# Last stage of a two-block kernel computed by token, its projection weights split early, and the order of banks and first loads changed

### What is the reference?

```python
# first_block: x (1, 512, 1024)
f = _swiglu(_rmsnorm(h, ffn1_pre_g[i]), ffn1_w_gate[i], ffn1_w_up[i], ffn1_w_down[i])
h = h + 0.5 * _rmsnorm(f, ffn1_post_g[i])
...
gate = jax.nn.sigmoid(_rmsnorm(h, ple_pre_g[i]) @ ple_w_gate[i])
e = p[i] @ ple_w_proj[i]
h = h + _rmsnorm(gate * e, ple_post_g[i])
# second_block
xn = _rmsnorm_2(h, norm_mix[i])
u = xn @ w_in[i]
...
h = h + jnp.concatenate([y_a, y_b, y_c], axis=-1) @ w_out[i]
gate = jax.nn.sigmoid((h @ w_ple_gate[i]).astype(jnp.float32)).astype(h.dtype)
h = h + gate * (p[i] @ w_ple_proj[i])
return _rmsnorm_2(h, norm_final)
```

### What was edited?

The last stage is rewritten by token. During the first gate group the residual is transposed to token rows (four transposes in each of eight places between its matmuls) and copied to `f`; gates and projections come out by token, so that gate times projection is added to `f`, squares are summed along a row by ScalarE's accumulator, and the final gain is a broadcast row `grow` loaded ahead. The two projection units stand ahead of the second gate group and are split into buffers of their own (`lhi`, `llo`). The second half runs token block by token block: gates of blocks 0 and 1, their projections, then block 2, then block 3, whose projection is made in two halves of 256 columns. Each block is normed and stored when it is ready. Besides, both `out2` groups take their banks in the order 1, 2, 3, 0, and VectorE's additions and splits there are interleaved; at the start the first weight unit is split ahead of the later columns of x, the transposes of columns 4 and 5 come one place later, and 16 matmuls of the identity (`fill`) are put before and between the first transposes; after the group `vg` the evictions come ahead of the split of a later unit; in the stage `p4` ScalarE norms the full row, where VectorE did half.

```diff
--- before.py
+++ after.py
...
+        lhi = at("lhi", [128, 2, 1024], F32R, ah_o)
+        llo = at("llo", [128, 2, 1024], F32R, al_o)
+        grow = at("grow", [128, 1024], F32, bh_o)
...
@@ -335,7 +338,7 @@
         tile_no = {(name, m): i for i, (name, m, n) in enumerate(tiles_in)}
         wout2 = A["w_out_2"][0]
         out2_k = [0, 1, 2, 3, 5, 6, 7, 4]
-        OUT2_ORDER = ((1, 2, 3, 0), (0, 1, 2, 3))
...
@@ -355,11 +358,19 @@
             add_units(("out2", c), wout_pieces(c * 512), KD, 512, OUT2_ORDER[c][-1])
         for c in range(2):
             halves("pg2", A["w_ple_gate_2"][0], KD, 0, (c,))
-            halves("pp2", A["w_ple_proj_2"][0], 2, 0, (c,))
+            if c == 0:
+                halves("pp2", A["w_ple_proj_2"][0], 2)
+        LAST = [plan["pp2", c][0] for c in range(2)]
         def read_of(n):
-            return (acc_done, end_of[n]) if n in end_of else (unit_read, n)
+            return (w_lo, n) if n in LAST else (acc_done, end_of[n]) if n in end_of else (unit_read, n)
+
+        def parts_of(n):
+
+            if n in LAST:
+                return lhi[:, LAST.index(n), :], llo[:, LAST.index(n), :]
+            return whi[:, n % SLOTS, :], wlo[:, n % SLOTS, :]
...
@@ -454,6 +465,10 @@
             return X[k // 2][:, (k % 2) * 256:(k % 2) * 256 + 256]
         ss0, ss1, bias0, rpost = (post[:, 4 * n:4 * n + 4] for n in range(4))
+
+        def kept(i, c):
+
+            return (stored if i % 2 else taken, ("h", i, c))
...
@@ -515,7 +530,7 @@
                         pe.wait_ge(h_done, (BOUNDARY[st], 2 * b + 1, 0))
                     for k in (2 * b, 2 * b + 1):
                         for i in (2 * half, 2 * half + 1):
-                            pe.wait_ge(normed_dve if b > 1 else normed_act, (st, i))
+                            pe.wait_ge(normed_dve if b > 1 and st != "p4" else normed_act, (st, i))
...
@@ -610,21 +620,30 @@
                         g_free[:] = [[(taken if hf == 0 else f_scaled, (name, hf, c, i))] for i in range(4)]
+            def fill(n):
+                for _ in range(n):
+                    pe.matmul(G[3][:, 0:128], ident[:, :], ident[:, :], True, True)
+
             pe.wait_ge(const, "ident")
+            fill(2)
             pe.wait_ge(g_in, "g")
             pe.transpose(X[2][:, 0:8], rows[0:8, :], ident[0:8, 0:8]).then_inc(*prep_mm.event("g"))
-            for k in range(4):
-                turn(k)
+            fill(4)
+            turn(0)
+            turn(1)
+            fill(10)
+            turn(2)
+            turn(3)
             def rest():
                 turn(6)
                 turn(7)
             hooks = pre_hooks("s0")
-            hooks[0, 0] = lambda: (turn(4), turn(5))
+            hooks[0, 1] = lambda: (turn(4), turn(5))
             hooks[2, 1] = rest
             background.append(prepare())
-            ffn("ffn1", XT["x0"], "p1", hooks, (3,))
+            ffn("ffn1", XT["x0"], "p1", hooks, (1,))
             for c in range(2):
...
@@ -966,33 +985,65 @@
                 g_free[:] = [[(h_done, ("x5", 4 * c + m))] for m in range(4)]
             drain(background)
-            gemm(("pg2", 0), XT["x5"], 4, pumps=(1, 3))
-            g_free[:] = [[(activated, ("pg2", m))] for m in range(4)]
-            gemm(("pp2", 0), PT["p2"], 4, pumps=(3,))
-            g_free[:] = [[(mixed, ("pg2", m))] for m in range(4)]
-
-            def sums():
-                pe.wait_ge(summed, ("fin", 3))
-                pe.wait_ge(exp_done, (PAIRS - 1, 1))
-                total("fin", "acc", columns(acts[0]), True)
-            gemm(("pg2", 1), XT["x5"], 4, pumps=(1, 3), hooks={(6, 0): sums})
-            g_free[:] = [[(activated, ("pg2", 4 + m))] for m in range(4)]
-            gemm(("pp2", 1), PT["p2"], 4, pumps=(3,))
-            post_sums("fin")
-
-
-            banks = [(X[1], None), (X[2], None), (X[3], None)] + [(G[i], (mixed, ("pg2", 4 + i))) for i in range(4)]
-            for n in range(8):
-                hf, i = n // 4, n % 4
-                bank, free = banks[n % 7]
-                if n == 7:
-                    pe.wait_ge(activated, ("out", 0))
-                elif free:
-                    pe.wait_ge(*free)
+
+            def to_token(i, c):
+
+                if c:
+                    pe.wait_ge(*kept(i, 0))
+                elif i < 2:
+                    pe.wait_ge(exp_done, (PAIRS - 1, 1))
+                elif i == 2:
+                    pe.wait_ge(pt_act, (PAIRS - 1, 0))
+                else:
+                    pe.wait_ge(scaled, ("p2", 1))
                 for j in range(4):
-                    pe.wait_ge(f_scaled, ("out", 4 * hf + j))
-                    t = pe.transpose(bank[:, j * 128:(j + 1) * 128], fs[4 * hf + j][:, i * 128:(i + 1) * 128], ident[:, :])
-                t.then_inc(*turned.event(("out", n)))
+                    pe.wait_ge(h_done, ("x5", 4 * c + j))
+                    t = pe.transpose(X[i][:, j * 128:(j + 1) * 128], hs[4 * c + j][:, i * 128:(i + 1) * 128], ident[:, :])
+                t.then_inc(*turned.event(("h", i, c)))
+
+            gemm(("pg2", 0), XT["x5"], 4, by_token=True,
+                 hooks={(2 + 4 * c, i): lambda i=i, c=c: to_token(i, c) for c in range(2) for i in range(4)})
+            g_free[:] = [[(activated, ("pg2", 0, i))] for i in range(4)]
+            gemm(("pp2", 0), PT["p2"], 4, by_token=True)
+
+            def gates(blocks_):
+                first = plan["pg2", 1][0]
+                for u in range(4):
+                    n = first + u
+                    pe.wait_ge(w_lo, n)
+                    for i in blocks_:
+                        if u == 0:
+                            pe.wait_ge(mixed, ("pg2", 0, i))
+                        for kk in range(2):
+                            hi, lo, _ = XT["x5"][2 * u + kk]
+                            wv = [w[:, kk * 512:(kk + 1) * 512] for w in parts_of(n)]
+                            for wi, xv in ((0, hi), (1, hi), (0, lo)):
+                                t = pe.matmul(G[i][:, :], xv[:, i * 128:(i + 1) * 128], wv[wi],
+                                              u == 0 and kk == 0 and wi == 0 and xv is hi, u == 3 and kk == 1 and xv is lo)
+                        if u == 3:
+                            t.then_inc(*acc_done.event((("pg2", 1), i)))
+
+            def embedded(i, bank, c0, c1, key):
+
+                pe.wait_ge(w_lo, LAST[1])
+                pe.wait_ge(*kept(i, 1))
+                for kk in range(2):
+                    hi, lo, _ = PT["p2"][kk]
+                    wv = [w[:, kk * 512 + c0:kk * 512 + c1] for w in parts_of(LAST[1])]
+                    for wi, xv in ((0, hi), (1, hi), (0, lo)):
+                        t = pe.matmul(bank[:, c0:c1], xv[:, i * 128:(i + 1) * 128], wv[wi],
+                                      kk == 0 and wi == 0 and xv is hi, kk == 1 and xv is lo)
+                t.then_inc(*acc_done.event((("pp2", 1), key)))
+
+            gates((0, 1))
+            embedded(0, X[0], 0, 512, 0)
+            embedded(1, X[1], 0, 512, 1)
+            gates((2,))
+            embedded(2, X[2], 0, 512, 2)
+            gates((3,))
+            embedded(3, X[3], 0, 256, 3)
+            pe.wait_ge(mixed, ("pg2", 1, 0))
+            embedded(3, X[0], 256, 512, 4)
         def scalar(act):
             background = []
...
@@ -1005,7 +1056,9 @@
                 act.wait_ge(raw_in[n % SLOTS], n)
                 if n >= SLOTS:
                     act.wait_ge(*read_of(n - SLOTS))
-                act.activation(whi[:, n % SLOTS, 0:size], raw[:, n % SLOTS, 0:size], ACT.Copy).then_inc(*w_hi.event(n))
+                if n == LAST[0]:
+                    act.wait_ge(acc_done, (("out2", 1), OUT2_ORDER[1][-1]))
+                act.activation(parts_of(n)[0][:, 0:size], raw[:, n % SLOTS, 0:size], ACT.Copy).then_inc(*w_hi.event(n))
             def ahead(n):
                 while split["n"] <= min(n + split["reach"], len(units) - 1):
...
@@ -1034,7 +1087,8 @@
             def norm_f(st, i):
                 act.wait_ge(r_done, (st, i))
-                act.activation(ft(i, 0), ft(i, 0), ACT.Copy, scale=rpost[:, i:i + 1]).then_inc(*normed_act.event((st, i)))
+                of = ftok[:, i, :] if st == "p4" else ft(i, 0)
+                act.activation(of, of, ACT.Copy, scale=rpost[:, i:i + 1]).then_inc(*normed_act.event((st, i)))
             def cross(st, pre, gain, head, factor):
...
@@ -1160,10 +1202,12 @@
                 cross(post, pre, gain, head, factor)
-            for k in range(4):
-                start_hi(k)
-                if k in (1, 3):
-                    split_hi()
+            start_hi(0)
+            split_hi()
+            start_hi(1)
+            start_hi(2)
+            start_hi(3)
+            split_hi()
             def first_tiles(k):
...
@@ -1431,9 +1475,12 @@
                 act.wait_ge(acc_done, (("vg",), i))
                 act.activation(vnt[:, i, 128:256], G[i][:, 0:128], ACT.Copy, scale=rtok[:, i:i + 1]).then_inc(*taken.event(("vg", i)))
```

(269 more changed lines are left out.)

### What does the profiler show before the change?

How to read it: one execution, slowest core, us unless ns; L and a number is a source line. 1 busy time by engine, 2 the same in 40 slices (tenths; PEclk the granted TensorE clock), 3 DMA queues, 4 the chain that set the end, 5 groups by cost and what they waited for, 6 DMA issues and landing times.

```text
span 1606.1 us, 19183 instructions
## 1 busy us (share of the span) xinstructions
PE 1579.2 (98%) x7902; PEld 1284.5 (80%) x7902; DVE 745.8 (46%) x1099; ACT 586.6 (37%) x932; POOL 170.5 (11%) x169
## 2 busy tenths in 40 slices
PE   7999999999999999999999999999999999999998
PEld 6778888888888777888888888888878776777787
DVE  5444223446545443444744323443663555566454
ACT  4323223236432233334522222323672432444333
POOL 2311001101013400110111000110111000001100
PEclk9999999999999999999999999999999999999999
DMA  4432333323332322333233233332225321211331
GB/s 144 133 93 92 104 93 94 103 92 92 92 90 82 104 79 79 93 113 97 79 92 104 94 93 104 92 98 86 95 83 125 83 53 41 53 44 50 96 101 66
DMA packets 123608, 144.61 MB, mean 90 GB/s; under 512 B 18769, under 2 KB 86497, under 8 KB 123521
## 3 DMA queue, kind: packets, MB, share of 16 engines
q1 hardware_dynamic: 122096, 138.57, 28.7%
q0 software_dynamic: 1424, 4.82, 1.2%
HBM read 141.26 MB, written 2.10 MB: 89 GB/s over the span
## 4 chain that ended last, share of the span: by engine, by line
PE 93%; DVE 3%; ACT 1%; issue 1%; DMA 1%; SPq 0%; DVEq 0%; ACTq 0%
PE G L57 86%; PE X L57 5%; PE X L60 2%; PE G L60 1%; DVE h L69 1%; DVE wlo L69 0%; DMA f<-in_x_dram 0%; DVE tmp_t L69 0%; DVE xl L72 0%; DMA raw<-in_w_in_dram 0%; DVE f L69 0%; ACT sq_t L63 0%; ACT whi L63 0%; ACT xh L63 0%; DVE h L72 0%
## 5 line engine op out<-in xcount | busy, mean ns | idle before, releaser
L69 DVE TENSOR_TENSOR wlo<-raw,whi 128x1024 fp32r<-128x1024 f32 (+2 forms) x261 | 315.2, 1216 | 505.1 <-ACT whi L63 504.7
L57 PE MATMUL G<-xh,whi 128*128 128x512 f32 (+1 forms) x1256 | 496.5, 395 | 5.9 <-DVE act_t L69 3.0
L57 PE MATMUL G<-xl,whi 128*128 128x512 f32 (+1 forms) x1256 | 487.1, 388 | 0.8 <-DVE xl L72 0.8
L57 PE MATMUL G<-xh,wlo 128*128 128x512 f32 (+1 forms) x1256 | 486.3, 387 | 0.0
L63 ACT ACTIVATE whi<-raw 128x1024 fp32r<-128x1024 f32 (+2 forms) x261 | 268.3, 1038 | 471.4 <-DMA raw<-in_ffn_w_up_dram 152.4
L57 PEld LDWEIGHTS G<-xh,whi 128*128 128x128 f32 x1256 | 236.2, 188 | 58.7 <-issue 9.5
L57 PEld LDWEIGHTS G<-xl,whi 128*128 128x128 f32 x1256 | 236.1, 188 | 49.9 <-DVE xl L72 1.2
L57 PEld LDWEIGHTS G<-xh,wlo 128*128 128x128 f32 x1256 | 236.4, 188 | 44.4
L69 POOL TENSOR_TENSOR tmp_t<-tmp_t,act_t 128x512 f32<-128x512 f32 x52 | 72.5, 1397 | 590.7 <-DVE tmp_t L69 470.4
L57 PE MATMUL G<-whi,ah 128*128 128x512 f32 x320 | 124.6, 389 | 0.0
L57 PE MATMUL G<-whi,al 128*128 128x512 f32 x320 | 124.5, 389 | 0.0
(11 more groups left out here) (237 smaller groups left out, 1723.0 us busy)
## 6 DMA issues: line engine op xcount, KB each, us to landing
raw<-in_w_in_dram SPq DMA_DIRECT2D x55, 512.0 KB, 3.7
raw<-in_ffn_w_gate_dram SPq DMA_DIRECT2D x88, 256.0 KB, 2.8
raw<-in_ffn_w_up_dram SPq DMA_DIRECT2D x88, 256.0 KB, 3.1
raw<-in_ffn_w_down_dram SPq DMA_DIRECT2D x44, 512.0 KB, 3.7
raw<-in_w_in_dram SPq DMA_DIRECT2D x12, 384.0 KB, 3.2
raw<-in_w_out_a_dram SPq DMA_DIRECT2D x8, 512.0 KB, 3.8
raw<-in_w_out_b_dram SPq DMA_DIRECT2D x8, 512.0 KB, 3.7
raw<-in_w_o_dram SPq DMA_DIRECT2D x8, 512.0 KB, 3.8
```

The costliest lines, as they stand in the source:

```text
L57: return self.e.matmul(out, lhs, rhs, start=start, stop=stop) if self.e else Idle()
L69: return self.e.tensor_tensor(*a) if self.e else Idle()
```

### How fast was the old version?

| | before |
|---|---|
| time, median of 3 (lowest to highest) | 1608.2 us (1607.19 to 1609.42) |
| the profiled execution: its time / its span | 1607.8 us / 1606.1 us |
| PE busy (matmuls) | 1579.2 us, 98% |
| PEld, DVE, ACT, POOL busy | 1284.5, 745.8, 586.6, 170.5 us |
| chain that ended last | PE 93%, DVE 3%, ACT 1%, issue 1%, DMA 1% |
| mean granted TensorE clock | 0.997 of full speed |

### What was predicted before the run?

TensorE, busy for 98% of the span, was taken to bound the kernel. Gains of 4 (last stage), 3.4 (`out2`), 3 (start) and 0.5 (evictions) gave 1608.2 - 11, about 1597; expected 1597.3 us, range 1591.5 to 1602.5.

### Did it help?

New time over old: 0.9881, so faster.

The changed kernel takes 1589.54 us (median of 4, 1588.83 to 1590.61), where the kernel before takes 1608.81 us beside it: a ratio of 0.9881 with a 95% interval of 0.9864 to 0.9899, or 19 us less. The profiled execution took 1588.83 us.

What follows compares the result with a forecast made beforehand.

Steps and rivals of the forecast that it cites:

- the last stage: The kernel's end: shorter tail saves 8.3 us, transposes moved into the first gate group cost some back; net gain 4 us.
- the stage `out2`: Boundary between its two groups: the 2.77 us wait and slow matmuls behind go, about 0.9 us returns; net 3.4 us.
- the start: Before the first projection matmul: splitting first brings it from 12.37 to about 10.6 us, filling keeps TensorE busy; about 3 us.
- a later eviction: The later evictions, place not named: perhaps another 0.5 us gained.
- The background work of the first feed-forward: First feed-forward: the prediction names no term for moving this work and counts no gain for it.
- The middle: Stages between start and `out2`: only the later evictions are priced, at perhaps 0.5 us.
- The transposes: Last stage: 32 move into the first gate group, 2.47 us for 16, some 4.9 us that nothing hides.
- The small matmuls for the sums of squares: Last stage: small matmuls dropped, taking about 0.5 us off the transposes' cost.
- The chain behind the last gate: Last stage, behind block 3's gate: 4.5 to 5 us of work, then a 3.4 us store; 8.3 us in all.
- The feared late weights: Second gate group: weights late behind ScalarE's and VectorE's queues cost 12 us or more, time 1612; slower given 0.03.

### Why the forecast had the way right and the gain too small

The 19 us are several small gains, most of them waits of TensorE that the change removes and the slow matmuls behind them; only a third comes from the new last stage. With the last stage of before put back and all else changed, the kernel took 1596.16 us, which is 12.8 us under the kernel before; the new last stage adds 6.6. The forecast summed 4 for the last stage, 3.4 for the stage `out2`, 3 for the start and 0.5 for a later eviction, 11 in all. Two steps made most of the miss. The background work of the first feed-forward was put at nothing and gave 2.6 us, and the last stage was put at 4 and gave 6.6. The middle (1.7 us short), the start (1.0) and `out2` (0.3) made the rest. What each step came to:

**The last stage was under-sized (4 forecast, 6.6 measured).** The mechanism was the one forecast: the transposes leave the tail and go in between the gate matmuls, and behind the last gate only a short chain is left. The terms were too cautious, all in one direction. The transposes were put at 4.9 us, from a stretch at the end of the old kernel where 16 took 2.47 us one behind the other. That end ran partly at the low clock: the granted clock was 0.50 from 1596 to 1599 us and 0.81 from 1599 to 1602, and twelve transposes there took even 2.80 us. So the row was dearer than transposes at full clock. In the new place four of them delay the next gate matmul by 0.46 us, eight times, so 3.7 us: the timeline of the changed kernel has a group's start and the matmul behind it as

```profile
1529.17 0.39 PE L57 MATMUL G<-whi,xl 128*128 128x512 f32 x1
1529.40 0.60 PE L60 MATMUL X<-ident,h 128*128 128x128 f32 x4
1529.75 0.48 PE L57 MATMUL G<-whi,xh 128*128 128x512 f32 x1
```

where 1529.40 to 1529.75 is the group, and another 0.1 us goes at the matmul behind. The small matmuls for the sums of squares, dropped with the old stage, were put at 0.5 us. They and a short wait beside them took 1.4: the old stage's gates and projections began at 1534.89 us and their last projection matmul ended at 1590.84, 55.95 us for 240 matmuls that need 54.5 at 0.227 each. The chain behind the last gate was put at 8.3 us and took 7.7, from 1579.43 to the end at 1587.1. The three misses are 1.2, 0.9 and 0.6 us.

**The tail's chain was read rightly.** The forecast had sigmoid, table load, square, root and scaling behind the last gate at 4.5 to 5 us and then a store of 3.4. ScalarE's part of it in the changed kernel:

```profile
1579.62 0.60 ACT L63 ACTIVATE act_t<-G 128x512 f32<-128x512 f32 x1 [0.75 <-PE G L57]
1580.24 1.28 ACT L63 ACT_TABLE_LOAD   x1
1582.70 0.29 ACT L63 ACTIVATE post<-post 128x1 f32<-128x1 f32 x1
1583.23 0.72 ACT L63 ACTIVATE f<-f,post 128x512 f32<-128x512 f32 x1 [0.23 <-DVE post L81]
```

The last gate's sigmoid, the load of the table for the root, the root and the scaling stand one behind the other. The last scaling (VectorE's, beside the last row) ends at 1583.98, 4.6 us behind the gate, and the span ends 3.1 us later, with the last store.

**In `out2` the sum came out and the cause was not named (3.4 forecast, 3.7 measured).** The forecast let the wait of 2.77 us at the boundary between the two groups go and gave back 0.9 us at the next one. It spoke of the order in which the banks are taken and not of VectorE's interleaved work. With the order alone changed, the kernel took the time of before (ratio 1.0002), and a wait of 2.72 us stood at the next boundary, so by the reason that the forecast gave its number would not have come out. With VectorE's additions and splits interleaved and the old order kept, the wait was 0.87 us and the kernel 3.1 us faster. In the kernel before, VectorE stood still for the high part from ScalarE between a bank's addition and its low part, so its additions came every 2.0 us, while TensorE fills a bank in 1.36. The order decides at which boundary the remaining wait of 0.8 to 0.9 us stands; the interleaving makes it small.

**The start was slightly under-sized (3 forecast, 4.0 measured).** The first projection matmul moved from 12.37 to 9.76 us, 0.8 earlier than forecast; the transposes ahead of it ran at full pace. Taking the 16 filling matmuls out cost about 2 us (1591.74 against 1589.54), and the trace showed the slow pace: eight transposes in 1.97 us instead of 1.06. That trace is still 1.9 us ahead of the kernel before at 37 us, which is left for splitting the first weights earlier and the rest of the new start; no run has that alone. The Trainium skill, "TensorE: Matmul & The Clock Gate", section "What's actually happening", has an idle TensorE at 1.2 GHz and a busy one at 2.4; the durations agree, as behind the first matmul those of the kernel before start 0.43 us apart and those of the changed kernel 0.23 to 0.24.

**The background work of the first feed-forward was not priced at all (0 forecast, 2.6 measured in the trace).** In the diff this is one number, `ffn(..., (3,))` become `(1,)`: copies, masks and small transposes that other stages need are done behind the second tile of a weight unit and no longer behind the fourth. Moved alone, they made the kernel before 3.4 us faster (1.9 to 4.8), and TensorE's wait on `act_t` fell from 3.0 to 0.6 us. In the kernel before, a background transpose came behind TensorE's last matmul of a group, and VectorE stood idle for 2.74 us at the copy that waits for it, before it evicted the bank that TensorE needed next. The forecast left this part of the diff out, though the wait was a row of the list of waits of before.

**The middle was nearly left out (0.5 forecast, 2.2 measured).** ScalarE's norm of the full row in the stage `p4` and the earlier evictions behind the group `vg` gained 1.8 us in the trace with nothing else changed, and 2.9 (1.3 to 4.5) in time. In the changed kernel they are 0.6 each. Another 0.9 us was gained at 1333 us, where the kernel before has a wait of 0.68 us with no releaser in the profile and the changed one has none. It was 0.13 long in the traces with only the background work or only the middle changed, 0.40 and 0.47 in those with only the order or only the interleaving, and 0.77 in that without the fills, so it varies with parts that do not touch it; what makes it stays open.

**The feared late weights did not come.** The strongest case for a slower kernel, the second gate group's weights arriving late, would show as waits on `wlo` in the last stage. The list of waits of the changed kernel has none.

### What carries over to other kernels?

Where an engine is 98% busy, as here, read the whole list of its waits and hold every line of the diff against it: three waits of one to three microseconds (2.77, 1.32 and 1.07), each ended by a neighbour engine that stood in program order at something else, gave as much here as a rewritten last stage (6.3 us against 6.6 in the traces). The wait at the boundary belonged to the engine that releases it: changing which bank comes first moved the wait, and giving the releaser a shorter chain removed most of it. Background work did harm behind the last tile of a group, just ahead of the next eviction, and none where its consumer had time left. And a row taken as a price should be looked up with its granted clock: the one for the transposes came from a slow stretch.

### What did the hardware show?

A wait of one to three microseconds is sometimes followed by a stretch at the low clock (the granted clock falls from 2.4 to 1.2 GHz) and sometimes not. In windows of 4 us the granted clock, as a mean share of full speed, is the third number from the end: first the kernel before, then that with the middle changed alone.

```profile
90.00:94.00 4.00, 4.00 (x19) 3.34 (x18) 2.64 (x4) 3.16 (x5) 1.90 (x2) 1.00 0.01 2
1510.00:1514.00 4.00, 3.56 (x10) 2.83 (x11) 2.21 (x3) 1.58 (x2) 0.00 (x0) 0.67 0.15 43
```

```profile
90.00:94.00 4.00, 3.99 (x11) 3.13 (x12) 2.91 (x5) 2.62 (x5) 2.53 (x2) 0.57 0.15 50
1511.00:1515.00 4.00, 3.98 (x18) 3.31 (x19) 1.92 (x2) 1.49 (x2) 0.00 (x0) 1.00 0.04 11
```

The waits ahead of these windows are nearly the same in both (1.07 us at 89 us in the kernel before, 2.8 to 2.9 at 1511), but the clock fell behind the second in one execution and behind the first in the other, each time for about 1.6 us of lost time (matmuls 0.43 us apart instead of 0.23). The other traces say the same. Four have the wait of 1.07 us: in three of them the clock behind it reads 0.57 to 0.61 (the middle, the interleaving and the order changed alone), in the kernel before 1.00. The four with the background work moved read 1.00 there. So a wait costs its own length and, in some executions, about 1.6 us more. A removed wait can therefore be worth more than one trace shows: moving the background work gave 2.6 us in the trace and 3.4 in the times, whose interval holds both, so this is likely and not shown. The times of the kernel before spread over 1604.3 to 1611.1 us (23 runs) and those of the changed one over 1588.8 to 1590.6; with 4 runs of the latter that is no more than a hint. The same page and section of the Trainium skill say that the activity window behind the clock is free-running and that the transition varies between runs. The traces agree with the second, as above; the first they cannot show.

At the start the granted clock in the profile does not show the slow stretch: the window from 9 to 14 us of the kernel without fills reads 1.00, while its matmuls take 0.63 us instead of 0.40.

```profile
9.00:14.00 5.00, 4.39 (x15) 3.82 (x16) 4.49 (x6) 2.74 (x4) 0.00 (x0) 1.00 1.10 359
```

There the durations have to be read instead.
